# A hybrid decoder layer, phase 1: the block choice of a pair moves on VectorE behind the first operation of the input gate

### What is the reference?

```python
h = rmsnorm(x, norm1_g) * (1.0 + sc1) + sh1
z = h @ w_in                                   # q | k | v | xr | gr
q, k = rmsnorm(q, q_norm_g), rmsnorm(k, k_norm_g)
# block choice: each query keeps its own block of 256 keys and the 3 best past ones
gate = einsum('bhsd,bhnd->bhsn', q, k_mean)    # k_mean: mean of k over each block
gate = where(past, gate, -inf); top_i = top_k(gate, 3)
# recurrence
xr = causal_dwconv(xr, conv_w, conv_b)
r, i = sigmoid(xr @ w_a + b_a), sigmoid(xr @ w_x + b_x)
log_a = -8.0 * r * softplus(-lam)
a = exp(log_a)
u = sqrt(-expm1(2.0 * log_a)) * (i * xr)       # "the root" times the input gate
hh = scan(a, u); lru = hh * gelu(gr)
```

### Which lines change?

On VectorE, `choose(p, 256)` leaves its place between `ht_evac(p + 1, 2)` and `garg(p, 0)` at the end of pair p, and stands inside `input_gate(p)`, which runs at the start of pair p + 1: behind the first operation and ahead of the wait for the root. Behind the last pair, `input_gate` now comes before `choice_evac`, which needs the choice. All instructions and all other engines' orders stay as they are.

```diff
                         e.scalar_tensor_tensor(out=I[:], in0=I[:], scalar=1.0, in1=XC[:], op0=ALU.add, op1=ALU.mult).then_inc(ix_ok, 1)
+                        choose(p, 256)
                         e.wait_ge(om_ok, p + 1)
                         e.wait_ge(ix_ok, p + 1)
                         e.tensor_tensor(out=I[:], in0=I[:], in1=R[:], op=ALU.mult).then_inc(u_ok, 1)
...
                             ht_evac(p + 1, 2)
-                        choose(p, 256)
                         garg(p, 0)
                         if nxt:
                             ht_evac(p + 1, 3)
...
                     p = NP
+                    input_gate(p - 1)
                     choice_evac(p - 1, 256)
-                    input_gate(p - 1)
                     for c in range(4):
                         scan(p - 1, c)
```

### What did one profiled run look like?

How to read it: one execution, slowest core, us unless ns; L and a number is a source line. 1 busy time by engine, 2 the same in 40 slices (tenths; PEclk the granted TensorE clock), 3 DMA queues, 4 the chain that set the end, 5 groups by cost and what they waited for, 6 DMA issues and landing times. The chain is left out here.

```text
span 3258.1 us, 76071 instructions; the slowest of 8 cores (3238.6 to 3258.1 us)
## 1 busy us (share of the span) xinstructions
PE 2776.7 (85%) x26151; PEld 1807.5 (55%) x26151; DVE 1641.9 (50%) x3842; ACT 2298.1 (71%) x3399; POOL 672.9 (21%) x830
## 2 busy tenths in 40 slices
PE   4477778777836979799899999789999999999998
PEld 1234344443425656566666666556666666666665
DVE  1377767776752232231121112356676666666665
ACT  0588888888846979799899999745555555555554
POOL 0123334243320000011110000012222222222222
PEclk8798888888867989899999999889999999999999
DMA  8333222332125142353422202301112111111100
GB/s 244 109 81 86 59 83 66 84 80 66 32 63 127 29 114 53 99 135 97 125 65 43 45 11 75 131 27 37 37 41 68 37 37 37 37 54 55 37 14 27
DMA packets 154578, 223.63 MB, mean 69 GB/s; under 512 B 11232, under 2 KB 118368, under 8 KB 152864
## 3 DMA queue, kind: packets, MB, share of 16 engines
q1 hardware_dynamic: 149856, 210.32, 23.2%
q0 software_dynamic: 4352, 8.46, 0.9%
HBM read 166.18 MB, written 52.58 MB: 67 GB/s over the span
## 5 line engine op out<-in xcount | busy, mean ns | idle before, releaser
L1192 ACT ACTIVATE PP<-SB 128x1024 bf16<-128x1024 f32 (+1 forms) x1104 | 1009.5, 1102 | 96.0 <-PE SB L1133 77.8
L1539 ACT ACTIVATE ACC<-PU,FCB,FCW 128x256 f32<-128x256 f32 x704 | 394.8, 563 | 519.0 <-PE PU L1448 517.4
L1448 PE MATMUL PU<-HT,WUP 128*128 128x258 bf16 x5632 | 718.7, 274 | 13.7 <-DVE ACC L1621 6.8
L1448 PEld LDWEIGHTS PU<-HT,WUP 128*128 128x128 bf16 x5632 | 537.5, 98 | 210.3 <-issue 61.8
L1133 PE MATMUL SB<-HEAD 96*128 96x256 bf16 x4096 | 644.2, 277 | 4.1 <-issue 4.1
L1616 DVE SCALAR_TENSOR_TENSOR ACC<-PU,FCW,ACC 128x256 f32<-128x256 f32 x704 | 339.5, 483 | 354.4 <-ACT ACC L1539 353.5
L1166 PE MATMUL OB<-HEAD,PP 128*128 128x65 bf16 x8576 | 452.4, 195 | 41.9 <-issue 9.7
L1166 PEld LDWEIGHTS OB<-HEAD,PP 128*128 128x128 bf16 x8576 | 362.8, 98 | 198.4 <-issue 182.9
L1693 POOL TENSOR_TENSOR ACTT<-ACC 128x256 bf16<-128x256 f32 x352 | 256.6, 729 | 854.6 <-ACT ACC L1543 852.1
L1219 DVE RECIPROCAL RD<-OB 128x2 f32<-128x2 f32 x128 | 21.8, 170 | 664.2 <-PE OB L1166 663.7
L1133 PEld LDWEIGHTS SB<-HEAD 96*128 96x128 bf16 x4096 | 330.8, 98 | 39.9 <-issue 7.4
(11 more groups left out here) (197 smaller groups left out, 3115.9 us busy)
## 6 DMA issues: line engine op xcount, KB each, us to landing
X<-xs SPq DMA_DIRECT2D x16, 2048.0 KB, 12.8
STG<-w_up SPq DMA_DIRECT2D x22, 1024.0 KB, 5.6
STG<-w_ada SPq DMA_DIRECT2D x16, 1024.0 KB, 7.2
XD<-xs SPq DMA_DIRECT2D x16, 1024.0 KB, 5.6
out<-XD SPq DMA_DIRECT2D x16, 1024.0 KB, 5.0
STG<-w_down SPq DMA_DIRECT2D x11, 1024.0 KB, 5.0
WIS<-w_in SPq DMA_DIRECT2D x8, 1280.0 KB, 15.2
WAS<-w_ada SPq DMA_DIRECT2D x4, 2048.0 KB, 13.6
```

What stands on the lines that cost most here:

```text
L1192: e.activation(out=PP[n % 4][:, 0:w], in_=SB[n % 3][:, 0:w], func=AF.Exp, scale=0.125).then_inc(p_ok, 1)
L1448: ins = e.matmul(PU[n % 3][:, 0:258], lhsT=WUP[:, kc, lo:lo + 128], rhs=HT3[q % 2][:, kc, :], start=kc == 0, stop=kc == 7)
L1539: e.activation(out=ACC[k % 3][:, half, :], in_=PU[n % 3][:, 0:256], func=AF.Identity, scale=FCW[:, mm, 0:1], bias=FCB[:, mm:mm + 1]).then_ ...
```

### How fast was the old version?

| what | value |
|---|---|
| time, median of 3 runs | 3260.02 us (3259.47 to 3416.54) |
| profiled execution, its own time | 3259.61 us |
| its span on the slowest core | 3258.1 us |
| spans of the 8 cores | 3238.6 to 3258.1 us |
| granted clock of the cores | 0.930 to 0.936 |
| TensorE matmul busy | 2776.7 us (85%) |
| ScalarE busy | 2298.1 us (71%) |
| VectorE busy | 1641.9 us (50%) |
| GpSimd busy | 672.9 us (21%) |

### What was expected?

Phase 1 was taken as bound by a chain mostly through ScalarE, passing through VectorE at a pair's end. 16 pairs at 1.9 us save 30, the last gives back 1: 3260 less 29 is 3231 us, between 3222 and 3246.

### Faster or slower?

New time over old: 0.994, so faster.

| | before | after |
|---|---|---|
| time, median | 3260.02 us | 3241.54 us (5 runs, 3236.85 to 3406.95) |
| ratio | | 0.994 (95% interval 0.9922 to 0.9957) |
| profiled execution, its own time | 3259.61 us | 3236.85 us |
| its span on the slowest core | 3258.1 us | 3235.3 us |
| TensorE matmul busy | 2776.7 us | 2744.2 us |

The highest values are executions in which one die ran at a lower clock; the ratio leaves them out. The kernel is 0.6% faster, some 18.5 us of the 29 us forecast. The gain lies in phase 1: its fifteen periods from root to root shrink by 19.1 us, and what follows the last root stays as it was. The first root also comes 2.7 us sooner (165.9 instead of 168.6 us, mean of 8 cores), but over all the kernels measured here that time scatters from 165.9 to 169.0 us, so no more than one pair's gain is read from it.

The account below looks back on a forecast made before the run.

Parts of the forecast that it names:

- the argument would start when the square ends: At a pair's end on VectorE: without the choice, the gelu's argument starts at the square's end, about 1.9 us earlier.
- the choice, longer than the wait for the root, would delay nothing at its new place: In the input gate: the 3.97 us choice outlasts the root by about 1.6 us, covered by a 2.87 us wait.
- The rival: Earlier gelu buys nothing, 1.6 us overrun reaches the path: 16 pairs lose 26 us, giving 3286 us; no separate chance.
- 16 pairs at 1.9 us is 30 us: Phase 1: gelu's tanh, second tanh and root each come 1.9 us sooner per pair, saving 30 us over 16 pairs.
- the last pair, where little can hide the choice, gives back about 1 us: At the last pair, little work can hide the choice, so about 1 us of the gain is lost.

Follow-up runs that it names:

- The fill: Kernel after with GpSimd's last square cut, plus 16 idle 128x512 matmuls on TensorE ahead of each first key sum: ratio 0.9859, profiled 3223.12 us.

### Why the prediction came out right in sign and too large in size

The main cause of the gain: before, at the end of each pair, VectorE did 4 us of block choice, for the last 1.9 us of which the gelu's square lay ready, and ScalarE's tanh waited 2.0 us for the gelu's argument. With the choice away, the stretch on ScalarE from that square to the first tanh fell from 3.79 to 2.68 us, the one to the second tanh by another 0.11, and the root followed as much sooner. The period of a pair fell from 50.87 to 49.60 us, which over fifteen periods is 19.1 us; the time went from 3260.02 to 3241.54 us, ratio 0.994 (0.9922 to 0.9957). The forecast was 3231 us. The gain came by the way that was forecast, but 18.5 of the 29 us arrived, as the gelu's argument, begun earlier, ran beside a GpSimd square and took 0.66 us longer.

Point by point:

- That the argument would start when the square ends: right. VectorE now waits 1.50 us for the square.
- That the choice, longer than the wait for the root, would delay nothing at its new place: right. Behind it and the input gate's second operation, VectorE still waited 1.8 us for ScalarE. With the sixteen MAX8 and the threshold left out of the choice, the period was 49.61 us against 49.60. The rival, that the choice would cost 26 us there, didn't come.
- "16 pairs at 1.9 us is 30 us": wrong in size; this is the step that failed. It took the argument's first operation at the 0.42 us of its old place in time. Begun earlier, it took 1.08 us in the mean, and about 1.27 us per pair arrived instead of 1.9.
- That the last pair, where little can hide the choice, gives back about 1 us: right in size, and in good part by luck. The last period from root to root shrank by 0.26 us (47.01 to 46.75) where the fourteen others shrank by 1.35 each, so 1.1 us is missing. TensorE did wait there for the choice, 0.3 to 0.5 us. But with the sixteen MAX8 and the threshold left out that wait was gone, and the last period was still 46.72 us. What changed beside it is TensorE's clock: from the first to the third key square of that pair it was 1.00 before, 0.72 after and 0.67 with the choice so shortened, and the stretch took 3.57, 5.35 and 4.99 us. This period differs by up to 2.3 us between the cores of the kernel after, so the clock as its cause is likely, not shown.

Where the rest of the 1.9 us went:

- A collision, 0.66 us per pair. Begun earlier, the argument's first operation, a tensor_scalar from SBUF to SBUF, falls beside GpSimd's square of a, and takes 1.08 us in the mean instead of 0.42: it ends 0.28 us behind the square. With that square cut to one element in the kernel after, the operation took 0.42 us and the stretch to the tanh 2.02 us instead of 2.68. With the operation in a form that takes one input from PSUM it took its usual 0.69 us beside the very same square. Sixteen MAX8 from SBUF to SBUF took 1.59 us beside such squares and clear of them, so it is the form that counts. The Trainium skill, "SBUF — State Buffer", section "Who interferes with whom", says that VectorE and GpSimd share a port pair as an exclusive lock, which a tensor_scalar in a two-port mode takes, while an instruction with at most one SBUF input outside those modes stays clear. These traces agree with that rule; they show the hold-up, not the lock itself.
- TensorE's clock. Behind the root TensorE stands 4.9 us without work, and its granted clock is then at 1.2 GHz for a while in both kernels. The move shifts which work meets the low clock: the stretch on ScalarE from the first to the third key square, behind the root, grew from 4.96 to 5.19 us, and with the square cut to 5.36, while the convolution's part of the pair became 0.3 us shorter at a granted clock of 0.96 instead of 0.93. With sixteen idle matmuls in that gap the clock stayed at 2.4 GHz there; the stretch was 4.03 us in the kernel after with the cut square and 4.20 in the kernel before. The periods of these two differ by 2.13 us, of which an estimated 0.29 is the threshold's hold-up, which the kernel before keeps. "TensorE: Matmul & The Clock Gate" of the Trainium skill, section "HAM oscillation — how this bites in real kernels", describes this pattern, waits between bursts of matmuls that let the clock fall again each time round. The traces agree, with waits for ScalarE where the page has waits for DMA.

Between the two kernels as they are, the slower stretch behind the root and the faster one ahead of the gelu's square nearly cancel (+0.23 and -0.31 us). So the collision is the loss that is shown there. Once it is taken away alone, 5.2 of 10 us arrive in the mean of 8 cores, and 7.4 on cores 0 to 3, whose granted clock in that execution was the one of the kernel after; there the stretch behind the root, 0.22 us longer, makes up the rest. The fill removes that stretch's slow clock, and its 1.3 us per pair go beyond what was missing; it doesn't part the clock from every wait that it moves.

### What carries over to other kernels?

Moving work out of an engine's way is worth the wait that ended last there, but price the operation that now starts earlier beside its new neighbours: look up which GpSimd instruction runs at that time, whether both work from SBUF, and whether the same form has taken longer beside it anywhere in a trace, as not every form does. In a tight loop, note where TensorE's idle gaps lie against its granted clock; an earlier start of one engine can move the slow clock onto a stretch that others wait for. And a change of half a per cent is better judged by the same stretch over all pairs and over cores of like granted clock than by the total.

### What did the runs show of the hardware?

- A VectorE operation held up by GpSimd shows in the trace as a longer duration, with no wait in front of it: 1.00 us instead of 0.42 beside a square, and 0.49 instead of 0.17 for a threshold of only 16 elements per row. Not every form is held up: of the 2048 MAX8 of the kernel before, 1980 lay beside GpSimd's work and took 0.18 us each, as clear of it. And not only tensor_scalar is: in that kernel the convolution's multiply-and-add, all in SBUF, takes 0.74 us clear of GpSimd and 2.7 in the mean where it meets GpSimd's product that writes LRN.
- Sixteen useless matmuls of 128x512 per pair made the kernel before faster, ratio 0.9946 (0.9922 to 0.997), and took 14.5 us from fifteen periods. From first to last root the granted clock of that kernel, mean of 8 cores, went from 0.88 to 0.93; put as time at 1.2 GHz, from 12.0 to 6.8 us per pair. The move of the choice alone brought it to 7.1 us per pair, yet for the whole period this was worth almost nothing beyond the gain at the tanh. From the first to the third key square, where ScalarE waits for TensorE, the clock had not risen: it was 0.66 before and 0.62 after, mean of the first fourteen pairs.
